# Weight loads given more steps each, the load and norm of x rebuilt, the first eight experts chosen ahead of the next eight, and two fp32 projection tiles in place of three

## The chip, the cores and the metric

The kernel runs on the 8 cores of one Trainium2 chip, two dies of four. Every core computes the 64 output tokens of its own; nothing is exchanged between cores. The metric is the device time of the slowest core in microseconds (us). A core has TensorE (matrix products into PSUM), VectorE, ScalarE, GpSimd and SyncE, which here only issues DMAs, and 16 DMA engines that move data between device memory and the core's on-chip memory.

## The reference

One layer of a decoder: a gated sum of two token mixers, then a product-key mixture of single-neuron experts (PEER).

```
xn = rms_norm(x, norm1_w)                                   # x (1, 512, 1024), fp32
p_rw, q_down, kv_down, k_pe, gA, gB = split(xn @ w_in)
y_a = RWKV7(p_rw)      # token shift, LoRAs, delta-rule scan over time, group norm
y_b = MLA(q_down, kv_down, k_pe)                            # 8 heads, causal softmax
h   = x + (sigmoid(gA) * y_a + sigmoid(gB) * y_b) @ w_out
hn  = rms_norm(h, norm2_w)
q   = (hn @ peer_w_query)                                   # 8 heads, 2 sides, 128 wide
sc  = q . peer_sub_keys                                     # 128 scores for each head and side
s_top, i_top = top_k(sc, 16)                                # of each side
best = top_k(all 16 x 16 sums, 16);  expert = 128 * i + j;  g = softmax(best scores)
out = h + sum over the 128 experts of g * gelu(hn . peer_u[expert]) * peer_v[expert]
```

The scan, the attention and the experts are 4 x 16 rounds for each core: heads are folded in two, so that 128 partitions hold 64 tokens times 2 head halves.

## The kernel before, in words

The program is written out by hand for each engine; semaphores order it, and an engine runs its list strictly in order. There are two phases.

**The trunk** (up to 281 us on core 2). x comes transposed, as eight blocks of 128 channels by 512 tokens. VectorE multiplies each by the norm's weight (line 1175, tile `xw`), ScalarE squares it (line 941), VectorE adds the squares (lines 1178 to 1182), TensorE sums them over partitions with `ones` out of the constants (line 489) and spreads the inverse root over rows (line 471); VectorE makes `xn` of it (line 1193). The combined projection is 21 tiles of `w_in`. The first three, `PLAIN` (wa, k0, k1), are multiplied in fp32 on `xw`, before the norm is known, and scaled behind (lines 1265 to 1267). The others take fp16 halves: each weight tile is split in a high half on ScalarE (line 932) and a low half on VectorE (line 1166), x likewise (lines 948, 1196, and 1515 on GpSimd), and TensorE adds three products (line 465). The weights stream through three slots, `ring`. Small LoRA products (lines 533, 534) stand between tiles k2 and r0 and between r0 and k3.

Then come the chunk products of the delta rule and a blockwise triangular inverse: 20 groups of products `first_product` (line 601; each adds one to `x_done`), with the matching second products two groups behind and parts of the attention beside them. Meanwhile SyncE loads the gates' weights, `w_gate`, eight blocks in two halves of 512 KB: `paced_gate_load(f, n)` issues the halves at `x_done` n and n + 1, and SyncE's list is in order, so that a half also waits for all that stands ahead of it, such as `level_ready`, which GpSimd completes at the end of its masks. After the inverse the scan goes over 8 chunks (line 852 is in each chunk), with attention and gate products in its gaps, then the output projections.

**The experts** (from 281 us). Query products (line 1588), their transposition (1598) and the scores (1607) are made for four rounds of heads, `l`. ScalarE copies the scores out of PSUM (line 1673) and VectorE takes the best 16 of either side, adds them in pairs and takes the best 16 of 256 (`best_of`, lines 1705 to 1709), and turns their positions into rows of the expert table (lines 1728 to 1736), which adds one to `picks_ready`. GpSimd then issues 64 indirect DMAs, `picks`, each of which gathers one row of 8 KB (`peer_u` and `peer_v` of the expert) for each of the 128 partitions, 1 MB in all (line 1782), into 19 slots; a slot is free again when TensorE has used its row. VectorE takes the dot product of each row (line 1762), ScalarE the gelu, VectorE the weight (line 1755), and TensorE adds the weighted second half (line 1642).

## Time and profile before

| | us |
|---|---|
| median of 3 runs (512.0 to 512.64) | 512.18 |
| the profiled execution's own time | 514.8 |
| its span on the slowest core, core 2 | 512.9 |
| spans of the 8 cores | 502.5 to 512.9 |
| busy on core 2: TensorE, VectorE, ScalarE, GpSimd | 381.2, 307.5, 147.1, 122.0 |

The page shows one execution on the slowest core. Its parts are the busy time of each engine, the span in 40 slices of 12.8 us (busy tenths, the clock granted to TensorE in tenths, and the DMA engines' share), the DMA queues, the chain of waits that ended last, the costliest groups of instructions, and the DMA issues. Beside it stand answers of the trace: timelines of one engine, the issues of DMAs, windows with busy times, and the same for other cores. Rows of the second slice line read from left to right; slice 24 begins at 307.7 us. In a timeline `[2.20 <-issue]` is idle time just before the row in which the engine waited for nothing that the profile shows. The DMA queues named "instruction" on the page's third part move 0.49 and 0.10 MB in 30 and 12 packets: they are the program itself, fetched while it runs.

### The profile page before, as it was taken

How to read it: one execution, taken by the hardware profiler on the slowest of the kernel's cores; microseconds unless marked ns; L12 is line 12 of the kernel's file. 1: busy time of each engine (PE TensorE's matmuls, PEld its weight loads, DVE VectorE, ACT ScalarE, POOL GpSimd, SP SyncE). 2: the span in 40 equal slices, each digit the busy share in tenths (PEclk: the TensorE clock that was granted, in tenths of full speed). 3: DMA queues.
4: the chain of work that ended last, by engine and by line, in shares of the span. 5: the costliest groups of instructions: out<-in, count | busy, mean ns of one | idle time of the engine just before them, and what ended most of it. 6: DMA issues, size and time to landing. Idle time of an engine off the chain costs nothing. (4 is left out here: it accounts for less than half of the span.)

```text
span 512.9 us, 9202 instructions; the slowest of 8 cores (502.5 to 512.9 us)
## 1 busy us (share of the span) xinstructions
PE 381.2 (74%) x3744; PEld 173.9 (34%) x3744; DVE 307.5 (60%) x671; ACT 147.1 (29%) x319; POOL 122.0 (24%) x125
## 2 busy tenths in 40 slices
PE   1998979898799588889986884256566656666656
PEld 0554434477457366635432432011111111111111
DVE  2587959957733578456542398998444444454444
ACT  3268792434456444212120211311000000000000
POOL 3860000001691000000000036437443333440000
PEclk9998989988999755699999887669655555555556
DMA  8734233113426543152799419999999999999994
GB/s 227 244 116 134 82 124 118 47 44 87 134 84 179 154 132 98 56 194 90 257 295 317 191 47 309 335 344 343 344 345 343 307 344 346 338 342 349 339 317 168
DMA packets 21642, 111.10 MB, mean 217 GB/s; under 512 B 2624, under 2 KB 3008, under 8 KB 12512
## 3 DMA queue, kind: packets, MB, share of 16 engines
q0 software_dynamic: 9504, 67.11, 38.4%
q1 hardware_dynamic: 11680, 43.17, 26.4%
q8 instruction: 30, 0.49, 0.4%
q10 hardware_dynamic: 416, 0.23, 0.2%
q14 instruction: 12, 0.10, 0.1%
HBM read 110.24 MB, written 0.26 MB: 215 GB/s over the span
## 5 line engine op out<-in xcount | busy, mean ns | idle before, releaser
L1642 PE MATMUL ps<-arena 128*64 128x512 f32 x256 | 112.5, 977 | 73.2 <-DVE arena L1755 71.7
L1762 DVE CUSTOM_DVE_ANT_0 arena<-arena 128x1024 f32<-128x1024 f32 x64 | 78.5, 1226 | 78.0 <-DMA arena<-in_peer_uv_dram,arena 77.8
L1782 POOL DMA_INDIRECT arena<-in_peer_uv_dram,arena x62 | 68.8, 1109 | 225.0 <-DVE arena L1736 146.4
L1642 PEld LDWEIGHTS ps<-arena 128*64 128x64 f32 x256 | 20.3, 191 | 166.0 <-issue 166.0
L1681 ACT ACTIVATE arena<-arena 128x1 f32<-128x1 f32 x64 | 13.0, 203 | 160.5 <-DVE arena L1762 159.4
L465 PE MATMUL ps<-arena 128*128 128x65 f16 (+2 forms) x408 | 52.1, 288 | 5.5 <-DVE arena L1166 5.5
L1528 POOL TENSOR_TENSOR arena<-arena,consts 128x512 f32<-128x512 f32 x20 | 25.7, 1316 | 93.4 <-PE ps L509 76.2
L465 PEld LDWEIGHTS ps<-arena 128*128 128x128 f16 (+1 forms) x408 | 26.4, 100 | 34.4 <-issue 9.6
L601 PE MATMUL ps<-arena 64*64 64x64 f32 x1152 | 29.4, 267 | 11.3 <-issue 4.9
L601 PEld LDWEIGHTS ps<-arena 64*64 64x64 f32 x1152 | 26.1, 176 | 23.6 <-issue 14.7
L481 PE MATMUL ps<-arena 128*128 128x512 f32 x48 | 22.9, 632 | 10.3 <-DVE arena L1175 10.3
L1392 DVE TENSOR_TENSOR arena<-ps,arena 128x512 f32<-128x512 f32 x16 | 11.1, 692 | 28.3 <-PE ps L601 28.2
L1166 DVE SCALAR_TENSOR_TENSOR arena<-arena 128x1024 f16<-128x1024 f32 (+1 forms) x18 | 20.4, 1133 | 9.4 <-ACT arena L932 9.4
L1106 ACT ACTIVATE arena<-ps 128x512 f32<-128x512 f32 x20 | 11.9, 596 | 37.5 <-PE ps L601 33.1
L1755 DVE TENSOR_SCALAR arena<-consts,arena 128x64 f32<-128x64 f32 x64 | 19.9, 311 | 0.0
L932 ACT ACTIVATE arena<-arena 128x1024 f16<-128x1024 f32 (+1 forms) x18 | 17.5, 977 | 3.8 <-DMA arena<-in_w_in_dram 3.8
L1588 PE MATMUL ps<-arena 128*64 128x512 f32 x64 | 17.8, 707 | 0.0
L1041 ACT ACTIVATE arena<-arena 64x256 f32<-64x256 f32 x40 | 16.6, 415 | 3.9 <-DVE arena L1328 3.2
L799 PE MATMUL ps<-arena 128*64 128x512 f32 x64 | 16.8, 613 | 0.0
L481 PEld LDWEIGHTS ps<-arena 128*128 128x128 f32 x48 | 9.5, 204 | 21.3 <-DVE arena L1175 11.7
L581 PE MATMUL ps<-arena 64*64 64x64 f32 x256 | 13.0, 268 | 2.4 <-DVE arena L1439 2.3
L581 PEld LDWEIGHTS ps<-arena 64*64 64x64 f32 x256 | 11.7, 178 | 8.0 <-issue 8.0
(310 smaller groups left out, 543.7 us busy)
## 6 DMA issues: line engine op xcount, KB each, us to landing
arena<-in_w_in_dram SPq DMA_DIRECT2D x19, 512.0 KB, 3.5
arena<-in_w_gate_dram SPq DMA_DIRECT2D x16, 512.0 KB, 4.8
arena<-in_w_q_dram SPq DMA_DIRECT2D x8, 1024.0 KB, 17.3
arena<-in_w_out_dram SPq DMA_DIRECT2D x8, 512.0 KB, 5.3
arena<-in_xT_dram SPq DMA_DIRECT2D x8, 256.0 KB, 7.3
arena<-in_mla_w_o_dram SPq DMA_DIRECT2D x4, 512.0 KB
arena<-in_rw_w_o_dram SPq DMA_DIRECT2D x4, 512.0 KB
arena<-in_peer_uv_dram,arena POOLq DMA_INDIRECT x66, 46.8
```

The lines of the kernel that those rows point to most:

```text
L465: last = pe.matmul(ps[0:m, bank_of(name), 0:cols.stop - cols.start], w[:, part_of(name), f, 0:m], xs[:, f, cols], start=f == 0 and w is w_ ...
L481: last = pe.matmul(ps[:, bank_of(TILES[n])], ring[n % NRAW][:, f], xw[:, f], start=f == 0, stop=f == KT - 1)
L581: last = pe.matmul(ps[HALF[e], bank_, q * C:(q + 1) * C], stationary[HALF[e], s_at + q], moving[HALF[e], m_at + q], start=True, stop=True)
L601: last = pe.matmul(ps[out, bank_ + b, i * C:(i + 1) * C], stationary[rows, s_at + q], moving[rows, m_at + q], start=True, stop=True)
L932: act.activation(w_hi[:, part_of(name), :, 0:tile_m(name)], tile_raw(name), ACT.Copy, scale=SCALE).then_inc(w_hi_ready, 1)
L1166: dve.scalar_tensor_tensor(w_lo[:, part_of(name), :, 0:m], tile_raw(name), SCALE, w_hi[:, part_of(name), :, 0:m], ALU.mult, ALU.subtract). ...
L1528: pool.tensor_tensor(group(dst, g), group(AabT, g), level_mask(f"level{level}_t", slice(0, P), GP), ALU.mult).then_inc(level_ready, 1)
L1588: last = pe.matmul(ps[HALF[b], 1 + l % 2], hwT[:, i, HALF[b]], k.w_q[l][b][:, i], start=i == 0, stop=i == 3)
L1642: last = pe.matmul(ps[HALF[b], 5 + b], weights[:, j % 4], rows[s][:, D + b * T:D + (b + 1) * T], start=False, stop=j == PICKS - 1)
L1755: dve.tensor_scalar(weights[:, j % 4], fold, acts[:, j:j + 1], gates[:, j:j + 1], ALU.mult, ALU.mult).then_inc(weight_ready, 1)
L1762: dve.tensor_tensor_reduce(junk, rows[s][:, 0:D], xrep, 1.0, 0.0, ALU.mult, ALU.add, dots[:, j:j + 1]).then_inc(dot_done, 1)
L1782: pool.indirect_dma_start(rows[s], None, io["peer_uv"], bass.IndirectOffsetOnAxis(ap=index[:, j:j + 1], axis=0)).then_inc(row_ld[s], 16)
```

## The change

It makes six edits.

1. x is loaded in four DMAs of two blocks in place of eight, and the first weight tile in two halves between them. ScalarE multiplies the odd blocks by the norm's weight, VectorE the even ones, and neither waits for the positions' load any more. TensorE starts with two and a half matmuls on zeros (`warm`).
2. `PLAIN` is wa and k0; k1 becomes a tile in fp16 halves, and moves behind gd0 and gd1. One step of k0 in place of two stands ahead of the spreading of the inverse root, and ScalarE's splitting of the first tiles comes between the halves of x in place of ahead of them.
3. The gate halves are issued at `x_done` 7 and 8, 9 and 10, 11 and 12, 13 and 14, 16 and 17, 18 and 19, in place of 4 to 7 (held back by `level_ready`), 8 to 11, 13, 14, 17, 18; the mask at 15 in place of 12.
4. The load of the own rows of x goes behind the last gate half, and `mla_w_o` is issued one block per chunk of the scan in place of two at every second.
5. In the first round of heads VectorE reads the scores in PSUM itself, and the rows of the best eight experts are made before the second eight are looked for; GpSimd waits for eight and for eight.
6. The rows of both sides are made in one operation each in place of one for either side.

```diff
-TILES = "wa k0 k1 gd0 gd1 k2 r0 k3 r1 kv0 r2 kv1 r3 v0 kpe v1 q0 v2 q1 v3 q2".split()
+TILES = "wa k0 gd0 gd1 k1 k2 r0 k3 r1 kv0 r2 kv1 r3 v0 kpe v1 q0 v2 q1 v3 q2".split()
 NARROW = ["kpe", "gd1"]
-PLAIN = ["wa", "k0", "k1"]
+PLAIN = ["wa", "k0"]
...
+    warm = k.view(0, [T])
...
-            def x_load(n):
-                sp.dma_start(x[:, n], io["xT"][n * P:(n + 1) * P, :]).then_inc(x_ld[n // 2], 16)
+            def x_load(pair):
+
+                rows = io["xT"][2 * pair * P:2 * (pair + 1) * P, :].rearrange("(n p) t -> p n t", p=P)
+                sp.dma_start(x[:, 2 * pair:2 * pair + 2], rows).then_inc(x_ld[pair], 16)
 
             def w_load(n):
                 sp.dma_start(ring[n % NRAW], io["w_in"][n]).then_inc(w_ld[n % NRAW], 16)
 
-            for n in range(2):
-                x_load(n)
-            w_load(0)
-            for n in range(2, KT):
-                x_load(n)
+            x_load(0)
+            for half in range(2):
+                part_ = slice(half * KT // 2, (half + 1) * KT // 2)
+                sp.dma_start(ring[0][:, part_], io["w_in"][0][:, part_]).then_inc(w_first_ld[half], 16)
+                x_load(1 + half)
+            x_load(3)
...
-                if n >= NPL:
+                if n >= NRAW:
...
-            paced_gate_load(2, GR)
-            paced_gate_load(3, GR + 2)
+            paced_gate_load(2, 7)
+            paced_gate_load(3, 9)
...
-            paced_gate_load(4, 2 * GR)
+            paced_gate_load(4, 11)
...
-            paced_gate_load(5, 2 * GR + 2)
-            sp.wait_ge(x_done, 3 * GR)
+            paced_gate_load(5, 13)
+            sp.wait_ge(x_done, 15)
             sp.dma_start(mask, io["mask"]).then_inc(mask_ld, 16)
             for b in range(2):
                 sp.dma_start(k.norm2_rows[HALF[b]], io["norm2_rows"][b:b + 1].to_broadcast([C, T])).then_inc(mask_ld, 16)
-            paced_gate_load(6, 3 * GR + 1)
-            sp.wait_ge(x_done, 3 * GR + 3)
-            sp.dma_start(k.x_own, io["x_own"]).then_inc(up_ld, 16)
-            paced_gate_load(7, 4 * GR + 1)
+            paced_gate_load(6, 16)
+            paced_gate_load(7, 18)
             sp.wait_ge(x_done, 5 * GR)
             sp.wait_ge(tt_out, NX + GR)
+            sp.dma_start(k.x_own, io["x_own"]).then_inc(up_ld, 16)
             for j in range(RT):
-                if j % 2 == 0:
-                    sp.wait_ge(sa_done, j // 2 + 1)
+                sp.wait_ge(sa_done, j // 2 + 1)
...
-                        pe.wait_ge(xw_ready, f + 1)
-                    if f == 0:
+                        pe.wait_ge(xw_odd_ready if f % 2 else xw_ready, f // 2 + 1)
+                    if n == 0 and f % (KT // 2) == 0:
+                        pe.wait_ge(w_first_ld[f // (KT // 2)], 16)
+                    elif n and f == 0:
                         pe.wait_ge(w_ld[n % NRAW], 16)
                     last = pe.matmul(ps[:, bank_of(TILES[n])], ring[n % NRAW][:, f], xw[:, f], start=f == 0, stop=f == KT - 1)
                 if f == KT - 1:
                     last.then_inc(tile_done, 1)
 
+            pe.wait_ge(warm_ready, 1)
+            for cols in (T, T, T // 2):
+                pe.matmul(ps[:, 0, 0:cols], warm[:, 0:P], warm[:, 0:cols], start=True, stop=True)
             project_plain(0, range(KT))
             pe.wait_ge(small_ld, 16)
             pe.wait_ge(total_ready, 1)
             for t in range(TT):
                 last = pe.matmul(ps[:, 0, t:t + 1], total[:, (KT - 1) % 2, t * P:(t + 1) * P], ones[:, 0:1], start=True, stop=True)
             last.then_inc(ss_done, 1)
-            project_plain(1, range(2))
+            project_plain(1, range(1))
             pe.wait_ge(rinv_ready, 1)
             for t in range(TT):
                 last = columns_of(small[:, t:t + 1], ps[:, 7, t * P:(t + 1) * P])
             last.then_inc(rstd_done, 1)
-            project_plain(1, range(2, KT))
-            project_plain(2, range(KT))
+            project_plain(1, range(1, KT))
...
-                act.wait_ge(x_ld[n // 2], 32)
+                act.wait_ge(x_ld[n // 2], 16)
+                if n % 2 == 0:
+                    act.activation(xw[:, n + 1], x[:, n + 1], ACT.Copy, scale=k.vec("norm1_w", n + 1)).then_inc(xw_odd_ready, 1)
                 act.activation(sq[:, n], x[:, n], ACT.Square).then_inc(sq_ready, 1)
             act.wait_ge(ss_done, 1)
             act.activation(small[:, 4:8], ps[:, 0, 0:TT], ACT.Sqrt, scale=1.0 / D, bias=k.eps[:, 0:1]).then_inc(rt_ready, 1)
-            for n in range(NPL, NPL + NPART - 1):
-                split_hi(n)
             for n in range(KT):
                 act.wait_ge(xn_ready, n + 1)
                 act.activation(x_hi[:, n], xn[:, n], ACT.Copy).then_inc(hi_ready, 1)
+                if n in (2, 4):
+                    split_hi(NPL + n // 2 - 1)
...
+            dve.memset(warm, 0.0).then_inc(warm_ready, 1)
             dve.memset(raw[:, 0:1], 0.0).then_inc(pad_ready, 1)
             dve.memset(k.eps[:, 0:1], EPS).then_inc(pad_ready, 1)
             dve.memset(k.eps[:, 1:2], GN_EPS)
-            dve.wait_ge(vec_ld, 16 * (1 + TT))
+            dve.wait_ge(vec_ld, 16)
             for n in range(KT):
-                dve.wait_ge(x_ld[n // 2], 32)
-                dve.tensor_scalar(xw[:, n], x[:, n], k.vec("norm1_w", n), None, ALU.mult).then_inc(xw_ready, 1)
+                if n % 2 == 0:
+                    dve.wait_ge(x_ld[n // 2], 16)
+                    dve.tensor_scalar(xw[:, n], x[:, n], k.vec("norm1_w", n), None, ALU.mult).then_inc(xw_ready, 1)
...
-                if n in (4, 6):
-                    split_lo(NPL + n // 2 - 2)
+                if n in (5, 7):
+                    split_lo(NPL + (n - 5) // 2)
...
-                if l >= 2:
-                    pe.wait_ge(sc_out, l - 1)
+                if l == 2:
+                    pe.wait_ge(picks_ready, 1)
+                if l == 3:
+                    pe.wait_ge(sc_out, 1)
...
-                act.wait_ge(sc_done, l + 1)
-                act.activation(sc[:, l].rearrange("p s n -> p (s n)"), ps[:, 3 + l % 2, 0:2 * NK], ACT.Copy).then_inc(sc_out, 1)
-                if l == 0:
+                if l:
+                    act.wait_ge(sc_done, l + 1)
+                    act.activation(sc[:, l].rearrange("p s n -> p (s n)"), ps[:, 3 + l % 2, 0:2 * NK], ACT.Copy).then_inc(sc_out, 1)
+                else:
...
+            def rows_of(l, first, n):
+
+                at_, own = slice(first, first + n), slice(l * TOPK + first, l * TOPK + first + n)
+                grid = [P, 2, n, TOPK]
+                link(dve.tensor_scalar(pos[:, 0, at_], best_i[:, at_], 4, None, ALU.logical_shift_right))
+                link(dve.tensor_scalar(pos[:, 1, at_], best_i[:, at_], 15, None, ALU.bitwise_and))
+                link(dve.tensor_copy(posf[:, :, at_], pos[:, :, at_]))
+                link(dve.tensor_tensor(hit[:, :, at_], posf[:, :, at_].unsqueeze(3).to_broadcast(grid), iota.to_broadcast(grid), ALU.is_equal))
+                link(dve.tensor_tensor(hit[:, :, at_], hit[:, :, at_], keyf.unsqueeze(2).to_broadcast(grid), ALU.mult))
+                link(dve.tensor_reduce(picked[:, :, at_], hit[:, :, at_], AX.X, ALU.add))
+                link(dve.scalar_tensor_tensor(index_f[:, own], picked[:, 0, at_], float(NK), picked[:, 1, at_], ALU.mult, ALU.add))
+                dve.tensor_copy(index[:, own], index_f[:, own]).then_inc(picks_ready, 1)
...
-                dve.wait_ge(sc_out, l + 1)
-                best_of([(sc[:, l, s], top[:, s], top_i[:, s], rest[:, s]) for s in range(2)])
+                if l:
+                    dve.wait_ge(sc_out, l)
+                    lists = [sc[:, l, s] for s in range(2)]
+                else:
+                    dve.wait_ge(sc_done, 1)
+                    lists = [ps[:, 3, s * NK:(s + 1) * NK] for s in range(2)]
+                best_of([(lists[s], top[:, s], top_i[:, s], rest[:, s]) for s in range(2)])
...
+                    rows_of(l, 0, TOPK)
+                else:
+
+                    best_of([(cand, best, best_i, cand_rest)], slice(0, 2))
+                    rows_of(l, 0, TOPK // 2)
+                    best_of([(cand, best, best_i, cand_rest)], slice(2, 5))
+                    dve.tensor_scalar(gates[:, own], best, best[:, 0:1], None, ALU.subtract).then_inc(gate_in, 1)
+                    rows_of(l, TOPK // 2, TOPK // 2)
...
-                if j % TOPK == 0:
-                    pool.wait_ge(picks_ready, j // TOPK + 1)
+                if j == 0:
+                    pool.wait_ge(picks_ready, 1)
+                if j == TOPK // 2:
+                    pool.wait_ge(picks_ready, 2)
+                if j and j % TOPK == 0:
+                    pool.wait_ge(picks_ready, j // TOPK + 2)
```

On VectorE, the first round of heads from the pairwise sums on. Before:

```order
L1722 TENSOR_TENSOR arena<-arena 128x256
L1705 MAX arena<-arena 128x8
L1706 MAX_INDEX arena<-arena 128x8
L1707 MATCH_REPLACE arena<-arena 128x256
L1708 MAX arena<-arena 128x8
L1709 MAX_INDEX arena<-arena 128x8
L1726 TENSOR_SCALAR arena<-arena 128x16
L1728 TENSOR_SCALAR arena<-arena 128x16
```

And in the changed kernel (`arena` is the on-chip memory):

```order
L1722 MAX arena<-arena 128x8
L1723 MAX_INDEX arena<-arena 128x8
L1738 TENSOR_SCALAR arena<-arena 128x8
L1739 TENSOR_SCALAR arena<-arena 128x8
L1740 CAST arena<-arena 128x2x8
L1741 TENSOR_TENSOR arena<-arena,consts 128x2x128
L1742 TENSOR_TENSOR arena<-arena 128x2x128
L1743 TENSOR_REDUCE arena<-arena 128x2x8
L1744 SCALAR_TENSOR_TENSOR arena<-arena 128x8
L1745 CAST arena<-arena 128x8
L1724 MATCH_REPLACE arena<-arena 128x256
```

The replacement and all that finds the second eight (line 1724 on, 1707 before) now stand behind the first eight rows.

On TensorE, from the first instruction to the norm. Before, with the semaphores each waits for:

```order
L481 MATMUL ps<-arena 128x512 [waits trunk_w_ld0,trunk_xw_ready]
L481 MATMUL ps<-arena 128x512 [waits trunk_xw_ready] x7
L489 MATMUL ps<-consts,arena 128x1 [waits trunk_total_ready,trunk_small_ld]
L489 MATMUL ps<-consts,arena 128x1 x3
L481 MATMUL ps<-arena 128x512 [waits trunk_w_ld1]
L481 MATMUL ps<-arena 128x512
L471 MATMUL ps<-consts,small 128x128 [waits trunk_rinv_ready]
```

And in the changed kernel (line 492 is the zeros, 486 the plain tiles, 497 the sum, 474 the spreading):

```order
L492 MATMUL ps<-arena 128x512 [waits trunk_warm_ready]
L492 MATMUL ps<-arena 128x512
L492 MATMUL ps<-arena 128x256
L486 MATMUL ps<-arena 128x512 [waits trunk_w_first_ld0,trunk_xw_ready]
L486 MATMUL ps<-arena 128x512 [waits trunk_xw_odd_ready]
...
L486 MATMUL ps<-arena 128x512 [waits trunk_w_first_ld1,trunk_xw_ready]
...
L497 MATMUL ps<-consts,arena 128x1 [waits trunk_total_ready,trunk_small_ld]
L497 MATMUL ps<-consts,arena 128x1 x3
L486 MATMUL ps<-arena 128x512 [waits trunk_w_ld1]
L474 MATMUL ps<-consts,small 128x128 [waits trunk_rinv_ready]
```

The sum of squares still waits for the constants (`small_ld`) as well as for the total; one plain step is left between it and the spreading.

On SyncE, behind the last gate halves. Before:

```order
L398 DMA arena<-in_mask_dram 128x512 [waits trunk_x_done]
L400 DMA arena<-in_norm_rows_dram 64x512 x2
L366 DMA arena<-in_w_gate_dram 128x1024 [waits trunk_x_done] x2
L403 DMA arena<-in_x_own_dram 128x512 [waits trunk_x_done]
L366 DMA arena<-in_w_gate_dram 128x1024 [waits trunk_x_done] x2
L410 DMA arena<-in_mla_w_o_dram 128x1024 [waits trunk_sa_done,trunk_tt_out,trunk_x_done]
```

And in the changed kernel:

```order
L403 DMA arena<-in_mask_dram 128x512 [waits trunk_x_done]
L405 DMA arena<-in_norm_rows_dram 64x512 x2
L371 DMA arena<-in_w_gate_dram 128x1024 [waits trunk_x_done] x4
L410 DMA arena<-in_x_own_dram 128x512 [waits trunk_tt_out,trunk_x_done]
L413 DMA arena<-in_mla_w_o_dram 128x1024 [waits trunk_sa_done] x4
```

The order of the gate loads is the same; what moves is the count of `x_done` each waits for, which the diff shows, and the own rows of x.

## Rows read from the trace of the kernel before

**Rows 1.** The page's part 2: busy tenths of the DMA engines in 40 slices.
```profile
DMA  8734233113426543152799419999999999999994
```

**Rows 2.** First gather in the timelines of GpSimd, cores 2 and 7: start, us, engine line op.
```profile
302.71 1.19 POOL L1782 DMA_INDIRECT arena<-in_peer_uv_dram,arena  x1 [146.42 <-DVE arena L1736]
...
292.75 1.18 POOL L1782 DMA_INDIRECT arena<-in_peer_uv_dram,arena  x1 [136.28 <-DVE arena L1736]
```

**Rows 3.** Spans of cores 2, 5 and 7: us from first to last instruction.
```profile
core 2: 512.9 us, clock 0.773
...
core 5: 512.9 us, clock 0.776
...
core 7: 502.5 us, clock 0.813
```

**Rows 4.** Matmuls of line 601 in the timelines of TensorE, cores 2, 2, 5, 5, 7: [idle before <-releaser].
```profile
168.10 0.82 PE L601 MATMUL ps<-arena 64*64 64x64 f32 x35 [2.20 <-issue]
...
175.44 1.55 PE L601 MATMUL ps<-arena 64*64 64x64 f32 x46 [2.69 <-issue]
...
168.87 0.82 PE L601 MATMUL ps<-arena 64*64 64x64 f32 x35 [1.93 <-issue]
...
175.63 0.92 PE L601 MATMUL ps<-arena 64*64 64x64 f32 x46 [1.16 <-issue]
...
172.57 0.92 PE L601 MATMUL ps<-arena 64*64 64x64 f32 x46 [1.32 <-issue]
```

**Rows 5.** Windows of cores 2, 2 and 7: us, engines' busy us (x), PEclk, DMA share, GB/s.
```profile
166.00:168.00 2.00, 0.00 (x0) 0.00 (x0) 0.00 (x0) 0.00 (x0) 0.00 (x0) 1.00 0.70 250
...
174.00:212.00 38.00, 31.42 (x666) 23.01 (x667) 25.36 (x40) 15.96 (x32) 0.00 (x0) 0.50 0.30 96
...
174.00:203.00 29.00, 20.45 (x650) 15.61 (x651) 24.17 (x39) 15.46 (x32) 0.00 (x0) 0.88 0.39 120
```

**Rows 6.** Timeline of SyncE's DMA issues, core 2: the burst of gate loads.
```profile
156.32 1.56 SPq L366 DMA_DIRECT2D arena<-in_w_gate_dram  x3
```

**Rows 7.** Weight loads of line 852, cores 2 and 7: duration ns min/median/max, first and last start us.
```profile
L852 PEld LDWEIGHTS ps<-arena x128: 129/135/223, 213.6 to 258.4; 64*64 64x64 f32 x128
...
L852 PEld LDWEIGHTS ps<-arena x128: 129/134/135, 203.0 to 248.4; 64*64 64x64 f32 x128
```

**Rows 8.** Timelines of ScalarE and of VectorE, core 2: the first head's choice.
```profile
291.91 0.38 ACT L1673 ACTIVATE arena<-ps 128x256 f32<-128x256 f32 x1 [7.40 <-PE ps L1607]
...
297.00 0.09 DVE L1707 MATCH_VALUE_LOAD arena<-arena 128x8 f32 x1
...
298.66 0.17 DVE L1728 TENSOR_SCALAR arena<-arena 128x16 uint32<-128x16 uint32 x1
...
300.66 0.42 DVE L1732 TENSOR_TENSOR arena<-arena,consts 128x256 f32<-128x256 f32 x1
...
302.03 0.18 DVE L1735 SCALAR_TENSOR_TENSOR arena<-arena 128x16 f32<-128x16 f32 x1
```

**Rows 9.** The beginning, core 2: SyncE and DMA issue (last column us to landing), VectorE.
```profile
6.46 0.71 SPq L342 DMA_DIRECT2D consts<-in_consts_dram  x1
...
consts<-in_consts_dram SPq DMA_DIRECT2D x1, 872.0 KB, 11.5
...
17.63 0.77 DVE L1180 TENSOR_TENSOR arena<-arena 128x512 f32<-128x512 f32 x1
...
22.54 0.69 DVE L1193 TENSOR_TENSOR arena<-arena,ps 128x512 f32<-128x512 f32 x1 [2.24 <-PE ps L471]
```

**Rows 10.** The projections, core 2: TensorE and ScalarE.
```profile
22.34 12.18 PE L481 MATMUL ps<-arena 128*128 128x512 f32 x28
...
84.18 5.35 PE L465 MATMUL ps<-arena 128*128 128x512 f16 x24
...
40.65 1.04 ACT L932 ACTIVATE arena<-arena 128x1024 f16<-128x1024 f32 x1
...
46.95 1.21 PE L465 MATMUL ps<-arena 128*128 128x65 f16 x24
```

36 lines of the change are left out of this document (16 added, 20 removed).

## The prediction

> **What bounds the kernel now.** I read the slice lines first. From slice 24 to slice 38 the DMA line stands at 9 in every slice [rows 1], and nothing else in the page is so full for so long: the gathers of the expert rows fill the DMA engines to the end. So I asked when they begin. Core 2 issues its first gather at 302.71, core 7 at 292.75 [rows 2], and their spans end at 512.9 and 502.5 [rows 3]: 210.2 and 209.7 us after it. The last 40% of the kernel is therefore a block of fixed length, and a core ends 210 us after its first gather. What an edit is worth is how far it moves that first gather on the slowest core; cores 2 and 5 are equally slow [rows 3].
>
> The first gather stands at the end of a chain with no slack: inverse, scan, output projections, queries, and VectorE's choice for the first heads. Then I asked why core 7 is 10 us ahead. The first weight load of line 852, where the scan begins, is at 213.6 on core 2 and 203.0 on core 7 [rows 7], 10.6 apart, and the gathers are 10.0 apart: the whole difference between the cores arises before the scan. It is in the inverse. There TensorE stops twice in the middle of a group of equal products, after 29 and after 18 of 64, with "issue" as the releaser: 2.20 and 2.69 us on core 2, 1.93 and 1.16 on core 5, the second one 1.32 on core 7 [rows 4]. During the first stop, 166 to 168 us, no engine of core 2 does anything while the DMA engines are 0.70 busy [rows 5]. What they carry is gate weights: SyncE issued three halves from 156.32 on, within 1.56 us, when `level_ready` let it go [rows 6], and more behind them. A stop at the same place of the program on every core, with data for every operand present, while a burst drains, is the next piece of the program waiting behind the burst. Behind these stops TensorE's granted clock on core 2 is 0.50, the 1.2 GHz level, from 174 to 212; on core 7 it is 0.88 on the mean from 174 to 203 [rows 5].
>
> The Trainium skill (Runtime: NRT & Kernel Launch, Instruction fetch mechanics) says that an engine's sequencer fetches the next block of its program over a DMA queue of its own while it works on the present one, and that the cost is mostly hidden. The trace agrees on the queue and differs on the cost, 4.89 us on core 2 [rows 4]. By that rule the third edit would be worth nothing; that is rival two.
>
> **A, the first eight experts earlier.** Three pieces leave the path ahead of the first gather. ScalarE's copy of the scores: 0.38 [rows 8]. The third to fifth stage of the choice among 256, and the gates: from 297.00 to 298.66, so 1.66 [rows 8]. The rows of the second side: the operations before were 256 elements wide for one side, and two sides of eight experts are 256 elements too, so three of six operations go, from 300.66 to 302.03, 1.37 [rows 8]. Sum 3.41. VectorE now reads the scores in PSUM with six operations. No row has such a read, so I bound it: at least nothing, at most as much as the copy that it saves, 0.38. I take nothing, since the scores are read as often as before and the same widths are read; the ends are 3.0 and 3.4. Behind the eight GpSimd must not run dry: in that time VectorE needs the 1.66 and another set of rows (298.66 to the end of the row of 302.03 and one more small operation, less 1.37, about 2.4), 4.1 in all, and eight gathers of 1 MB hold the DMA engines some 24 (64 in 210 less the start and the tail). The second eight come 0.8 later than now and wait for nobody. The later rounds save a little on VectorE, under the gathers: nothing.
>
> The Trainium skill (Perfetto Trace Analysis, Optimizing Scalar/DVE Operations) puts VectorE's fixed cost at about 60 ns on on-chip memory and 125 ns on PSUM. Six reads would then cost 0.4 us, an estimate from that page, and A would be 3.0. No row here reads scores that way.
>
> **B, the beginning and the projections.** VectorE's adding of squares ends at 17.63 + 0.77 = 18.40 and the spread norm reaches it at 22.54 [rows 9]. Without the wait for the positions, and with half of `xw` on ScalarE, I put the total at 16.6. But the sum over partitions needs the constants too, and they land at 6.46 + 11.5 = 17.96 [rows 9]; the bytes ahead of them in the queue are the same. So only 0.44 of 1.8 is had; the constants are late next. One plain step less stands ahead of the spreading: 28 matmul records in 12.18 are 14 steps of 0.87 [rows 10]. `xn` starts 1.3 earlier.
>
> k1 costs 8 x 0.87 = 6.96 on TensorE now and 5.35 as fp16 tile [rows 10], 1.6 less, but it takes a split of 1.04 on ScalarE and 1.2 on VectorE and stands behind the halves of x. k0's seven steps cover only about 6 us of the 10 that the halves of x need, so TensorE idles some 4 us that k1 filled. And the split of k2 now takes the place behind the sine and tanh tables that r0's has, which starts at 40.65 [rows 10]. Moved by what goes ahead of it (3.1: the 1.3, and VectorE's 2 us of waiting for ScalarE), it starts at 37.5, its low half is there at 39.9, k2 ends at 45.2 and the LoRA products at 47.1. Now r0 starts at 46.95 [rows 10]. B is 0. The ends: the whole 1.3 gets through, or TensorE, idle in the gap, falls to its lower level under k2, which I price by the LoRA products, 3.2 at that level before 46.95 where they would take 1.9: 1.3 more. The zeros run before any data is there and cost nothing.
>
> **C, the gate loads apart.** At `x_done` 7 and on, one half per group, at most two halves are in flight where the program's next piece is fetched, in place of four or five. With nothing left of its two stops core 2 gains 4.89, core 5 only 1.93 + 1.16 = 3.09 [rows 4]. The slowest of eight counts, and that would be core 5. I take 3.0, with 0.1 left of the stops, and no gain of clock: one core in eight that falls to 0.50 as core 2 does [rows 5] is enough to decide the time. The ends are a gain of 10.6, if the slowest core comes to core 7's 203.0 [rows 7], and nothing.
>
> The other loads (edit four, mask, own rows) move behind work that does not wait for them: the DMA line has 5, 2 and 7 in slices 17 to 19, where the `w_b` and `w_a` blocks fall [rows 1], so there is room. If it were gone the output projection would wait for four blocks, 2 MB, some 6 us at the gathers' rate. I count nothing.
>
> **Sum.** 3.4 + 0 + 3.0 = 6.4. The profiled execution took 514.8 with a span of 512.9 [rows 3]; it becomes 508.4. The median of the runs shown is 512.18, 2.6 below it, so 505.8.
>
> **The rivals.** One: the clock stays up. The stops are what precedes the fall on core 2, and core 7 holds 0.88; against it, the groups also wait on VectorE between products, which no edit removes. The slowest core would gain about 8 in C: 512.2 - 3.4 - 8 = 500.8. Two: the stops are not the loads' doing, or another stop takes their place: C is 0, and 508.8. Three: a load in every group now meets every piece of the program. From group 12 to 19, eight groups of 64 products with their weight loads, there are about four such pieces, which now pass without a stop on core 2. At 2.69 each [rows 4] they cost 10.8, less the 4.9 that goes: 512.2 - 3.4 + 5.9 = 514.7. It decides from 2.1 us a piece; for it speaks that the loads now run to the last group, against it that one half at a time is drained before the next. Four: the whole change moves nothing, because the gathers of the eight cores share the memory and the block is longer when it begins earlier; cores 2 and 7, 10 us apart with equal blocks, speak against it.
>
> **How the numbers follow.** The forecast, 503.5 to 507.5, 0.45; rival one 0.2; rival two 0.23; rival three 0.05; four, or a sum that comes out within 0.2% for other reasons, 0.04; the rest, 0.03, is a gain above all of these. What a measurement of this kernel can tell from no change is 0.2%, 1.0 us. Faster 0.91, same 0.04, slower 0.05. For 8 in 10 I take 500.0 to 509.5, which holds the forecast, the clock's case nearly and rival two.
>
> **What would show it.** A: the first gather 3.4 us nearer to the first scores than now, no gap in the DMA line behind it, and 210 us from the first gather to the end on each core. B: the sum of squares starts within 0.2 of the constants' landing and not of VectorE's total; r0 starts within 1.3 of 46.95. C: "issue" rows in line 601's groups 8 and 10 under 1 us on every core, and no new ones above 1 us behind; the first of the scan's line 852 near 210.6 on the slowest core. Wrong it would be if the gather block came out longer than 211, if the stops stood unchanged with one half in flight, or if the slowest core's clock stayed up.

## The result, and the profile after

The changed kernel takes 510.51 us, the median of 18 runs (507.47 to 512.41), against 513.55 for the kernel before, measured beside it (18 runs, 512.0 to 516.12). The ratio is 0.9937, 95% interval 0.992 to 0.9954: 3.2 us faster, where 6.4 were forecast. 505.8 and its range, 500.0 to 509.5, both lie below the result. Some executions of any of these kernels take some per cent longer, with a lower granted clock on one die; the ratios leave them out, the medians further below do not.

Its profiled execution took 512.41 us, with a span of 510.6 on the slowest core. The lines that answer to [rows 1] and [rows 3], from the page and from the list of the cores:

```profile
PEclk8879998998999965699999798559755655555558
DMA  7834233213240656253699619999999999999995
...
core 1: 499.9 us, clock 0.804
core 2: 506.8 us, clock 0.784
...
core 5: 510.6 us, clock 0.786
...
core 7: 507.7 us, clock 0.777
```

The end of the kernel is as it was: DMA at 9 from slice 24 on. Which core is fast has changed: core 7 ended 10.4 us ahead of the slowest before and ends 2.9 ahead now, while core 1 ends 10.7 ahead. The first gather of the slowest core, from GpSimd's timeline, as in [rows 2]:

```profile
301.25 1.18 POOL L1820 DMA_INDIRECT arena<-in_peer_uv_dram,arena  x1 [139.71 <-DVE arena L1745]
```

510.6 less 301.25 is 209.4, the same block as before (210.2 and 209.7). So nearly all of the change's effect lies ahead of the first gather.

One execution differs from the next by a microsecond or two on a core, so I compare stages by the mean of the eight cores in the profiled execution. Each column is the start of a piece of work on the core's own clock: the first eighth of `xn` on VectorE, the first product of tile r0, the one product behind all projections (rk), the first weight load of the scan, the first gather.

```
                 xn    r0    r0-xn    rk     scan   gather  span
before          23.2  47.0   23.9   105.5   209.2   298.9   508.3
after           21.9  49.4   27.5   109.1   209.5   296.4   504.9
```

Three of the numbers can be set beside the prediction at once. From the query products to the first gather it was 19.1 us and is 15.8: A, 3.3. From the first product of line 601 (now 608) to the scan it was 75.1 and is 71.8: 3.3, the place of C. And rk is 3.6 later, where B had been put at nothing. What is left is small: from the scan to the query products it is 0.5 longer, and the block of gathers is 208.5 in place of 209.4 on the mean; neither was followed up.

### The profile page after: what moved, and what is told of

Same layout as the page of the kernel before. It is cut to its first block and busy times, and to the rows that moved or that the text cites. A ratio compares the mean times of both kernels' runs of the same rounds, so it can differ in the third digit from the quotient of the medians.

```text
span 510.6 us, 9227 instructions; the slowest of 8 cores (499.9 to 510.6 us)
## 1 busy us (share of the span) xinstructions
PE 378.3 (74%) x3758; PEld 172.5 (34%) x3758; DVE 306.0 (60%) x663; ACT 150.5 (29%) x324; POOL 121.5 (24%) x125
## 3 DMA queue, kind: packets, MB, share of 16 engines
q1 hardware_dynamic: 11760, 43.17, 27.5%
## 5 line engine op out<-in xcount | busy, mean ns | idle before, releaser
L1658 PE MATMUL ps<-arena 128*64 128x512 f32 x256 | 108.5, 941 | 76.2 <-DVE arena L1789 73.4
L468 PE MATMUL ps<-arena 128*128 128x512 f16 (+2 forms) x432 | 60.4, 300 | 10.8 <-DVE arena L1176 6.9
L468 PEld LDWEIGHTS ps<-arena 128*128 128x128 f16 (+1 forms) x432 | 29.9, 102 | 43.9 <-issue 16.5
L608 PE MATMUL ps<-arena 64*64 64x64 f32 x1152 | 27.8, 253 | 9.8 <-DVE arena L1405 5.4
L608 PEld LDWEIGHTS ps<-arena 64*64 64x64 f32 x1152 | 24.3, 162 | 21.3 <-issue 13.4
L1176 DVE SCALAR_TENSOR_TENSOR arena<-arena 128x1024 f16<-128x1024 f32 (+1 forms) x19 | 22.0, 1158 | 11.3 <-ACT arena L939 11.3
L1405 DVE TENSOR_TENSOR arena<-ps,arena 128x512 f32<-128x512 f32 x16 | 10.9, 684 | 24.3 <-PE ps L608 24.2
L1116 ACT ACTIVATE arena<-ps 128x512 f32<-128x512 f32 x20 | 11.9, 596 | 32.5 <-PE ps L608 28.0
L486 PE MATMUL ps<-arena 128*128 128x512 f32 x32 | 17.2, 690 | 2.3 <-DMA arena<-in_w_in_dram 2.3
L939 ACT ACTIVATE arena<-arena 128x1024 f16<-128x1024 f32 (+1 forms) x19 | 18.6, 978 | 0.0
L806 PE MATMUL ps<-arena 128*64 128x512 f32 x64 | 16.8, 613 | 0.0
L1602 PE MATMUL ps<-arena 128*64 128x512 f32 x64 | 16.5, 661 | 0.0
L588 PE MATMUL ps<-arena 64*64 64x64 f32 x256 | 12.9, 266 | 2.8 <-DVE arena L1452 2.6
L588 PEld LDWEIGHTS ps<-arena 64*64 64x64 f32 x256 | 11.6, 177 | 8.4 <-issue 8.3
L1036 ACT ACTIVATE arena<-ps,small 128x512 f32<-128x512 f32 (+2 forms) x13 | 6.6, 508 | 25.9 <-PE ps L468 25.9
## 6 DMA issues: line engine op xcount, KB each, us to landing
arena<-in_w_in_dram SPq DMA_DIRECT2D x18, 512.0 KB, 4.0
arena<-in_w_gate_dram SPq DMA_DIRECT2D x16, 512.0 KB, 4.8
arena<-in_w_out_dram SPq DMA_DIRECT2D x8, 512.0 KB, 5.1
arena<-in_xT_dram SPq DMA_DIRECT2D x4, 512.0 KB, 8.4
arena<-in_mla_w_o_dram SPq DMA_DIRECT2D x4, 512.0 KB
arena<-in_rw_w_o_dram SPq DMA_DIRECT2D x4, 512.0 KB
```

The lines of the kernel that those rows point to most:

```text
L468: last = pe.matmul(ps[0:m, bank_of(name), 0:cols.stop - cols.start], w[:, part_of(name), f, 0:m], xs[:, f, cols], start=f == 0 and w is w_ ...
L486: last = pe.matmul(ps[:, bank_of(TILES[n])], ring[n % NRAW][:, f], xw[:, f], start=f == 0, stop=f == KT - 1)
L588: last = pe.matmul(ps[HALF[e], bank_, q * C:(q + 1) * C], stationary[HALF[e], s_at + q], moving[HALF[e], m_at + q], start=True, stop=True)
L608: last = pe.matmul(ps[out, bank_ + b, i * C:(i + 1) * C], stationary[rows, s_at + q], moving[rows, m_at + q], start=True, stop=True)
L939: act.activation(w_hi[:, part_of(name), :, 0:tile_m(name)], tile_raw(name), ACT.Copy, scale=SCALE).then_inc(w_hi_ready, 1)
L1176: dve.scalar_tensor_tensor(w_lo[:, part_of(name), :, 0:m], tile_raw(name), SCALE, w_hi[:, part_of(name), :, 0:m], ALU.mult, ALU.subtract). ...
```

## Where B went wrong, as the trace shows it

TensorE's timeline of core 3 from 24 us on (start, us, line, products, and idle time before them with its releaser), of the changed kernel:

```profile
24.70 1.88 PE L486 MATMUL ps<-arena 128*128 128x512 f32 x4
27.08 0.48 PE L468 MATMUL ps<-arena 128*128 128x65 f16 x9 [0.51 <-DVE arena L1176]
28.19 0.25 PE L468 MATMUL ps<-arena 128*128 128x65 f16 x3 [0.62 <-POOL arena L1529]
28.74 0.25 PE L468 MATMUL ps<-arena 128*128 128x65 f16 x3 [0.29 <-DVE arena L1209]
29.75 0.25 PE L468 MATMUL ps<-arena 128*128 128x65 f16 x3 [0.76 <-POOL arena L1529]
31.23 0.32 PE L468 MATMUL ps<-arena 128*128 128x65 f16 x3 [1.23 <-ACT arena L956]
32.53 13.93 PE L468 MATMUL ps<-arena 128*128 128x65 f16 x75 [0.97 <-POOL arena L1529]
```

and the same stretch of the kernel before:

```profile
23.19 12.18 PE L481 MATMUL ps<-arena 128*128 128x512 f32 x28
35.21 7.19 PE L465 MATMUL ps<-arena 128*128 128x65 f16 x72
44.56 0.67 PE L533 MATMUL ps<-arena 64*128 64x512 f32 x1 [2.16 <-DVE arena L1267]
```

Before, the last 16 records of the 28 (k1, 7 us) ran while the halves of x were made, and gd0, gd1 and k2, 72 products, then took 7.19 without a stop. Now gd0, the first half-precision tile, waits for x six times, 4.4 us in all, and what follows the last eighth is the end of gd0, gd1, k1 and k2: 13.93. Behind the gap the clock is down, as the windows of core 3 show (columns: busy us of each engine, then the granted clock, DMA share, GB/s):

```profile
28.00:32.00 4.00, 1.08 (x12) 0.67 (x12) 3.09 (x5) 2.40 (x4) 2.06 (x3) 0.86 0.61 240
32.00:36.00 4.00, 3.47 (x32) 2.22 (x33) 3.77 (x5) 3.86 (x11) 2.11 (x3) 0.50 0.29 98
36.00:40.00 4.00, 4.00 (x16) 1.63 (x15) 3.54 (x6) 3.99 (x6) 0.00 (x0) 0.79 0.10 39
```

The granted clock was 0.50 for a time between 30 and 40 us on all eight cores of this execution, and 1.00 throughout that stretch on all eight before. So there were two candidates for the loss: the lower clock, and k1's place on the path, whatever the clock.

The same stretch hides a third thing, on VectorE. From the first `xn` to its last low half of x, its wait for ScalarE fell from 2.1 us to 0.2 on the mean, as forecast, but its own operations there grew from 9.1 to 10.3 us. GpSimd makes every second low half of x (line 1515, now 1529). Core 2 before, and then changed:

```profile
28.39 1.22 DVE L1166 SCALAR_TENSOR_TENSOR arena<-arena 128x1024 f16<-128x1024 f32 x1
...
28.43 2.20 POOL L1515 TENSOR_TENSOR arena<-arena 128x512 f16<-128x512 f32 x1 [0.90 <-ACT arena L948]
```

```profile
26.98 1.16 POOL L1529 TENSOR_TENSOR arena<-arena 128x512 f16<-128x512 f32 x1 [0.91 <-ACT arena L956]
...
27.13 2.08 DVE L1176 SCALAR_TENSOR_TENSOR arena<-arena 128x1024 f16<-128x1024 f32 x1
```

Whichever of the two starts second takes longer by about the time that the first still runs. In the kernel before no low half on VectorE, of x or of a weight tile, started under one of GpSimd's; in the changed kernel 22 on the eight cores do, and each ends the same 0.28, 0.55 or 1.08 us (by its size) after GpSimd's has ended.

A second fall of the clock is visible at 78. The two big tiles behind the kk2 sum, of the kernel before and after, core 3:

```profile
69.09 7.77 PE L465 MATMUL ps<-arena 128*128 128x512 f16 x48 [2.17 <-DVE arena L1166]
77.25 5.34 PE L465 MATMUL ps<-arena 128*128 128x512 f16 x24 [0.39 <-DVE arena L1166]
```

```profile
69.69 6.09 PE L468 MATMUL ps<-arena 128*128 128x512 f16 x48 [2.18 <-DVE arena L1176]
77.85 7.03 PE L468 MATMUL ps<-arena 128*128 128x512 f16 x24 [2.07 <-DVE arena L1176]
```

Both pay about 1.7 us for a spell at the lower clock. Before, it fell into the first group (7.77 for 6.08), and the wait behind it shrank from 2.08 to 0.39, so it was free on five cores of eight. After, it falls into the second group (7.03 for 5.34) on seven cores of eight (one before), with nothing behind it to shrink.

## The experiments

Ratios are to the kernel before, run beside each; its median drifted from 513.3 to 517.6 between the four groups of runs, so ratios and not medians are compared, and a difference of ratios from two groups is known to some 0.3% at best. The times of one column go from the profiled execution.

### One part at a time

The kernel before with the picks alone (A):

> The kernel before with one part of the change alone: the first eight picks earlier (ScalarE's copy of the first scores gone, the choice among 256 in two halves, both sides' rows in one operation). Theory (each part gives what its own stretch shows, and the beginning takes it back): from the query products to the first gather 15.8 us on the mean in place of 19.1, as in the whole change, the block from the first gather to the end about 209 as before, time 3.3 us under the kernel before. Rival (the block of gathers is longer when it begins earlier): first gather 3.3 earlier and the time less than 1 us better. Stretches ahead of the queries as before: product rk at 105.5 on the mean.

Measured: 0.994, 0.9919 to 0.9962; from the queries to the first gather 15.6 on the mean, block 208.8, rk 105.0, scan 208.8. A is worth 3.1 us alone and passes through whole.

The loads alone (C), and with them the mask and the own rows. (The `mla_w_o` loads of edit four do not change: the waits come out as the first and first, second and second count of `sa_done` in both kernels, and only the own rows now stand ahead of them.)

```diff
-            paced_gate_load(2, GR)
-            paced_gate_load(3, GR + 2)
+            paced_gate_load(2, 7)
+            paced_gate_load(3, 9)
...
-            paced_gate_load(6, 3 * GR + 1)
+            paced_gate_load(6, 16)
```

> The kernel before with the loads of SyncE alone spread (gate weights, mask, own rows, first block of the output weights). Theory: TensorE's issue stops in the middle of line 601's groups, 2.20 and 2.69 us on core 2 before, stay under 1.6 us, the stretch from the first of line 601's products to the scan takes 71.8 us on the mean of the cores in place of 75.1, and the time is 3.3 us better than before. Rival (the stops depend on when the program reaches the piece, so that without the 3.6 us by which the changed kernel's beginning is late they meet a load again): the stretch stays above 74 us and the time is within 1 us of before. Second rival (the gain is only the clock's later fall, which the late beginning brings): stops gone, stretch above 74.

Measured: 0.992, 0.9903 to 0.9938. From line 601's first product to the scan 72.5 in place of 75.1 (71.8 had been expected), and the longest "issue" stop in that stretch is 0.95 us. Summed from 128 to 212 us and averaged over the cores, idle time with "issue" as its releaser went from 3.1 us to 0.3. Both rivals fall: the stops are gone with the beginning untouched, and the stretch is under 74. The clock has little part in it: on core 2 it is 0.69 from 174 to 212, against 0.50 in [rows 5], but on the mean of the cores 0.64 against 0.62:

```profile
174.00:212.00 38.00, 28.63 (x626) 20.89 (x626) 27.69 (x46) 15.09 (x31) 0.00 (x0) 0.69 0.49 148
```

That the stops are waits for the program itself, which the prediction argued, the DMA records show. Queue 8, "instruction", moves the program in packets of 16 KB, mostly 3 to 9 us apart. Between 110 and 212 us there are 62 stops of TensorE over 0.5 us with "issue" as releaser in seven kernels (before, changed, A, C and B alone, A with C, and the changed one with three plain tiles), and each of the 62 ends 1.1 to 1.6 us after such a packet has landed. On core 2 before, the packet ahead of the first stop does not start until 165.28, behind the burst; with the loads apart it starts at 161.45. The queues of core 2 from 157 to 165 us, before and with the loads apart:

```profile
q1 hardware_dynamic: 467, 1.74, 83.3%
```

```profile
q1 hardware_dynamic: 288, 1.05, 37.7%
q8 instruction: 1, 0.02, 0.7%
```

The beginning and the projections alone (B):

> The kernel before with the beginning rebuilt and two fp32 tiles in place of three, without the other two parts. Theory: this part alone costs what the two others give: r0's first product at 49.4 on the mean in place of 47.0, product rk at 109.1 in place of 105.5, time 3 to 4 us above the kernel before. Rival (the stretch behind it absorbs the delay, as the waits of the inverse change with the phase): rk at 109 but the scan's first product at 209 as before, and the time within 1 us of before.

Measured: 1.0123, with the wide interval 1.0053 to 1.0193; r0 at 48.0, rk at 107.1, both later than before (47.0 and 105.5), though by less than the 49.4 and 109.1 expected; here xn began at 20.8. The scan's first load is at 208.7, the mean span 508.7: this one execution shows no loss at the end. The ratio rests on two runs, 513.96 and 516.82, so that B alone costs is likely, not shown. The phase does matter in this execution: with no load moved, line 601's stretch is 73.4 in place of 75.1 and the idle time with "issue" 1.8 in place of 3.1, so part of B's delay is given back in the inverse.

A and C without B:

> The kernel before with the picks and the loads changed, its beginning and its three plain tiles as they were. Theory (the two parts add up, and the new beginning is what took the rest): 0.994 x 0.992 = 0.986 of the kernel before, 7 us less, so 3 to 4 us under the changed kernel; rk at 105, scan at 206, first gather at 292. Rival (both gains are the same gain, cut at a common bound in the gathers): ratio no better than 0.992.

Measured: 505.87, ratio 0.9815, 0.9783 to 0.9847; rk 104.9, scan 206.1, first gather 292.2, mean span 501.9. The changed kernel is 0.9937, so by the ratios B costs it 1.2%, 6.3 us; by rk it is 4.2, by the medians 4.6, and by the mean span of the profiled executions 3.0. The gain of A and C is also 0.5% more than the 0.986 of the two apart, which stays open. That B costs is clear, its price is 3 to 6 us. Spans of the profiled execution, slowest and fastest core:

```profile
core 1: 506.2 us, clock 0.783
core 2: 499.5 us, clock 0.798
```

### The two edits inside B

The changed kernel with its third plain tile back:

```diff
-TILES = "wa k0 gd0 gd1 k1 k2 ...
-PLAIN = ["wa", "k0"]
+TILES = "wa k0 k1 gd0 gd1 k2 ...
+PLAIN = ["wa", "k0", "k1"]
             project_plain(1, range(1, KT))
+            project_plain(2, range(KT))
```

> The changed kernel with k1 an fp32 tile again, in its old place behind k0 (three plain tiles); x's beginning as rebuilt, picks and loads as changed. Theory (the gap on TensorE under the halves of x, which k1 covered, costs: lower clock from 32 to 38 us and the late k2): granted clock 1.00 from 24 to 42 us on every core, the LoRA products' first at 43 in place of 47.5, rk at 104.2 to 105 in place of 109.1, time 4 to 5 us under the changed kernel and 7 to 8 under the kernel before. Rival (the beginning's new order of ScalarE and VectorE is what costs, not the missing tile): rk stays above 108 and the time within 1 us of the changed kernel.

Measured: 505.79, ratio 0.9832, 0.9807 to 0.9857; r0 at 44.1, rk at 103.7, mean span 499.9. TensorE of core 0:

```profile
21.58 12.18 PE L486 MATMUL ps<-arena 128*128 128x512 f32 x28
33.60 7.04 PE L468 MATMUL ps<-arena 128*128 128x65 f16 x72
41.38 0.66 PE L541 MATMUL ps<-arena 64*128 64x512 f32 x1 [0.74 <-DVE arena L1281]
```

No gap under x, 0.74 us of waiting ahead of the LoRA products in place of 2.08, and these 2.4 us earlier than on core 0 before. The rival falls: the new order of ScalarE and VectorE is not the loss. Clock 1.00 from 24 to 42 held on seven cores of eight; core 3 was still at 0.50 to 26, a fall that began at 19, where TensorE had waited for the constants.

The other way round, x's beginning as it was and only the tile changed:

> The kernel before with picks and loads changed and two plain tiles in place of three (k1 in half precision behind gd1), x's beginning as it was. Theory (the two edits of the beginning have opposite signs; the missing tile is the loss): first xn to r0 at 27 to 29 in place of 23.5, r0 at 50 to 52, time 4 to 6 us above the kernel with picks and loads alone (0.9815 of the kernel before), so 0.991 to 0.994. Rival (the loss is in the new order of ScalarE and VectorE, the splits between the eighths): r0 within 1.5 of 46.6 and 0.983 to 0.985.

Measured: 513.74, ratio 0.9969, 0.9942 to 0.9996. First xn to r0 27.3 in place of 23.5, r0 at 52.0, rk at 111.0. Set beside 0.9815 the tile costs 1.5%. The four kernels that have A and C in common:

```
                                xn    r0    r0-xn    rk    scan   span   ratio
old beginning, three tiles     23.1  46.6   23.5   104.9  206.1  501.9  0.9815
new beginning, three tiles     22.0  44.1   22.1   103.7  204.3  499.9  0.9832
old beginning, two tiles       24.7  52.0   27.3   111.0  210.6  507.5  0.9969
new beginning, two (changed)   21.9  49.4   27.5   109.1  209.5  504.9  0.9937
```

So B holds two edits of opposite sign. The rebuilt beginning brings r0 2.4 and 2.6 us forward in the two pairs; the missing tile puts it back by 5.3 or 5.4. (Counted from xn the tile costs 3.8 with the old beginning and 5.4 with the new one; with the old one and two tiles x itself came late in that execution.) In time the missing tile costs 5 to 8 us, and the rebuilt beginning with three tiles gives nothing that the intervals show, though rk is 1.2 and the scan 1.8 earlier.

### Is it the clock?

Unused products on the constants, laid into the waits for the eighths of x, keep TensorE busy:

```diff
+            def fill(bank_, count):
+                for _ in range(count):
+                    pe.matmul(ps[:, bank_, 0:P], ident, ident, start=True, stop=True)
...
                     if n == NPL:
+                        if f >= 1:
+                            fill(0, 4)
                         pe.wait_ge(hi_ready, f + 1)
```

> The changed kernel with four products of 128 columns on the constants, results unused, ahead of each wait for a further eighth of x in the first half-precision tile (28 in all, some 0.13 us each at full clock, 3.6 us in a gap of 3.9). Theory one (the low clock behind the gap is most of the loss): granted clock 1.00 from 24 to 60 us, the 48 products of k1 and k2 take 10.7 in place of 12.3, r0 at 47.8 in place of 49.4, time 1.5 us under the changed kernel. Theory two (the gap itself and k1 behind it are the loss, the clock only goes with them): clock 1.00 but r0 within 0.5 of 49.4. In neither does r0 come to 44, where three plain tiles put it.

Measured: 510.54, ratio 0.9911, 0.9871 to 0.9951. The clock stood at 1.00 on all eight cores from 24 to 60 us, and r0 still came 27.4 after xn. Part of that is the filling itself: four take about 1.0 us (0.25 each, not the 0.13 expected), more than most of the waits, and the last three products of gd0 began 13.5 us after xn on core 3 in place of 11.9. So it could not tell the theories apart, and ten products did it better:

> The changed kernel with ten unused products of 128 columns in place of twenty-eight, laid only where TensorE stood longest for an eighth of x: one ahead of the fourth, two, four and three ahead of the sixth, seventh and eighth (0.27 us each in a row, idle there 0.62, 0.76, 1.23 and 0.97). The first eighth of xn to r0 was 27.5 us in the changed kernel and 27.4 with twenty-eight, which held the clock and delayed the first tile by 1.6. Theory one (low clock costs 1.6 us there): clock 1.00 from 24 to 60, xn to r0 25.8 to 26.2, time 1 to 2 us under the changed kernel. Theory two (the clock is no cost, since another engine bounds k1 and k2): clock 1.00 and the distance at 27.4. In neither is it the 22.1 to 23.5 of three plain tiles.

Measured: 512.52, ratio 0.995, 0.9926 to 0.9974, no better than the changed kernel. Not all cores held the clock: four had 1.00 from 24 to 60, four a spell at the lower level between 30 and 36. On core 0, which held it:

```profile
33.90 6.38 PE L473 MATMUL ps<-arena 128*128 128x65 f16 x51
41.40 5.34 PE L473 MATMUL ps<-arena 128*128 128x512 f16 x24 [1.12 <-DVE arena L1181]
```

gd0's end, gd1 and k1 are done at full clock, and then TensorE stands for 1.12 us until VectorE has k2's low half (line 1181 there), at 41.40. On the mean r0 came 27.1 after xn, and 27.0 on the four cores whose clock held. Theory one, 25.8 to 26.2, falls: the clock hides behind something that is due at almost the same moment. k2's split stands behind the sine and tanh tables. Moved ahead of them, without and with the ten products:

```diff
             split_hi(NPL + 2)
+            split_hi(NPL + 3)
             act.wait_ge(ang_ready, 2)
...
             split_lo(NPL + 2)
+            split_lo(NPL + 3)
```

> The changed kernel with k2's split into high and low halves moved ahead of ScalarE's sine and tanh tables (it stands behind them, and the kernel with ten unused products, whose clock held, waited 1.1 to 1.6 us for it), no unused products. Two bounds in parallel (TensorE at its lower clock reaches k2 just when the split does): removing one alone moves little, so first xn to r0 stays within 0.5 of 27.5 us, clock 0.50 from 32 to 37 as before. If the split alone were the bound: 26.0 to 26.5.

> The same with the ten unused products in the waits for the eighths of x, so that both bounds go. Two bounds: first xn to r0 at 25.5 to 26.0 on cores whose clock holds, 1.4 less than with the products alone (27.06 on the mean), rk at 106, time 1 to 2 us under the changed kernel, and still 3 or more above the one with three plain tiles. Rival (a third bound, ScalarE's or VectorE's turn behind the split, as the tables and VectorE's mixes now come 1 to 2.4 us later): 26.8 or more, because the LoRA products wait for the tanh.

Measured, without: xn to r0 27.5, clock at 0.50 in the stretch as before; its times (513.59 to 525.85) are too few and too far apart for a ratio, so only the profile is used. With: 27.7, ratio 0.9936, 0.9902 to 0.9971. The rival holds: there is a bound in what stands behind the split, though it is not the tanh. Core 0 of the second:

```profile
35.41 1.23 DVE L1182 SCALAR_TENSOR_TENSOR arena<-arena 128x1024 f16<-128x1024 f32 x1 [0.84 <-ACT arena L944]
...
41.71 0.46 DVE L1295 SCALAR_TENSOR_TENSOR arena<-ps,small,arena 128x64 f32<-128x64 f32 x2
...
42.04 5.35 PE L473 MATMUL ps<-arena 128*128 128x512 f16 x24 [1.69 <-DVE arena L1295]
```

k2's low half is ready at 36.6 and k2 begins at 42.04. It waits for gd0's token shift (line 1295), which frees the bank of PSUM that k2 writes: there are three such banks, gd0, gd1 and k1 have them, and k2 is the fourth. gd0's shift stands behind ScalarE's tables and VectorE's six operations on wa and k0, and the earlier split has pushed all of these back. Counted from the first `xn`, on the mean of the cores:

```
                                 k1 done   k2's low half   gd0's shift   k2 begins
changed                            20.4        19.6            18.1         20.3
with ten products                  19.1        19.6            18.1         19.9
with both, split moved             18.8        15.1            20.4         20.5
```

(The end of a product is modelled, so the next can begin a little before it.) In the changed kernel TensorE itself, at its lower clock, holds k2; the split is ready 0.7 us earlier and the bank 2.2 us earlier, and the bank becomes the bound only because the split was moved ahead of gd0's shift. So removing the clock alone gives 0.4 us and moving the split as well takes it back. With three plain tiles k2 is the third, with a bank of its own and its split ahead of the tables. Whether an order exists in which all three are gone, and r0 comes 26 after xn, was not tried.

### The second fall

Products ahead of the waits for kv1 and v0, first twelve each, in the changed kernel and with three tiles:

> As the one before, with 12 such products also ahead of the two waits for VectorE's splits of kv1 and v0 (2.18 and 2.08 us of idle TensorE at 68 to 80 us; 12 take 1.6). Theory: the clock's fall that sits in v0 (7.03 us in place of 5.34, on seven cores of eight) goes, the distance from the kk2 sum to rk is 40.7 on every core in place of 42.4, and rk is at 105.7 in place of 109.1. Rival (the fall comes with something other than TensorE's idle time and only moves): the distance stays 42.4 on most cores.

> Three plain tiles on the rebuilt beginning, with the 12 products ahead of the waits for kv1 and v0. Theory: no core shows 7.03 or 7.77 us in these tiles, rk 0.8 us earlier than with three plain tiles alone, where five cores of eight had the fall exposed, and 0 to 1.5 us less time. Rival: the fall moves into the next tiles behind and the time is that of three plain tiles (0.983 of the kernel before).

Measured: 0.993 (0.9899 to 0.9961) and 0.9825 (0.9792 to 0.9858), both as without them. No core of the sixteen shows 7.03 or 7.77 any more, but the idle time ahead of both tiles is 0.0: twelve are too many, and the delay eats most or all of the gain (kk2 to rk 41.1 in both, where three tiles alone have 41.1 and the changed kernel 41.6; rk of the first at 108.1 and not 105.7). With seven, in the changed kernel:

> The changed kernel with seven such products ahead of the waits for kv1 and v0 (1.9 us in waits of 2.18 and 2.08; twelve had taken 3.2 and filled the waits over). Theory: no core has 7.03 us in v0, the distance from the kk2 sum to rk is 40.0 to 40.3 on the mean in place of 41.6, time about 1.3 us under the changed kernel. Rival (the fall moves to a tile behind): distance at 41 or more.

```profile
68.89 6.10 PE L474 MATMUL ps<-arena 128*128 128x512 f16 x48 [0.33 <-DVE arena L1182]
...
77.05 5.35 PE L474 MATMUL ps<-arena 128*128 128x512 f16 x24 [0.41 <-DVE arena L1182]
```

Measured: kk2 to rk 40.0 on every core, where the changed kernel has 41.6: the whole of the exposed fall. Time 510.96, ratio 0.9914, 0.9886 to 0.9942, which is 1.2 us under 0.9937 and inside the intervals.

### A version that beats both

Three plain tiles, the rebuilt beginning, A and C, seven products in each late wait, and k0's first step in the wait for the constants:

```diff
             project_plain(0, range(KT))
+            project_plain(1, range(1))
             pe.wait_ge(small_ld, 16)
...
-            project_plain(1, range(1))
+            project_plain(1, range(1, 2))
```

> Three plain tiles on the rebuilt beginning, picks and loads as changed, with k0's first step moved ahead of the wait for the constants (0.87 us in an idle of 1.2), its second where the first was, and seven unused products ahead of the waits for kv1 and v0. Theory: 0.9 us earlier at r0, clock 1.00 from 16 to 28 on every core, kk2 to rk at 40.2, so rk at 102 in place of 103.7 and a time 1 to 2 us under that with three plain tiles (0.983 of the kernel before), 0.980. Rival (what is gained ahead of the inverse is lost in it, as rebuilding the beginning gained 1.2 us at rk over the old one and nothing in time): 0.982 to 0.984.

```profile
18.18 1.05 PE L504 MATMUL ps<-consts,arena 128*128 128x1 f32 x8 [0.40 <-DMA consts<-in_consts_dram]
```

Measured: 504.56, ratio 0.9788, 0.9754 to 0.9822, the fastest of all; rk at 101.3 on the mean. The wait for the constants is 0.40 (1.18 on core 5 of the changed kernel), and the clock is 1.00 from 16 to 60 us on every core, where with three tiles alone two cores had fallen at 19 and 20. By the ratio it is 10.9 us under the kernel before; over three tiles alone (0.9832) the gain is 2.3 us by the ratios, with intervals that overlap.

## Why the prediction was wrong, point by point

**What bounds the kernel.** Right. From the first gather to the end it was 207.3 to 210.9 on the eight cores, and every microsecond of A reached the end.

**A, 3.4.** Right: 3.3 from the queries to the gather in the changed kernel, 0.6% alone. The open bound, six reads of the scores in PSUM, is settled by VectorE's timeline of the changed kernel, core 5: the pair of maxima takes 0.50 there, and 0.49 on the copy in the kernel before.

```profile
293.89 0.50 DVE L1722 MAX8 arena<-ps 128x8 f32<-128x128 f32 x2 [0.85 <-PE ps L1623]
294.50 0.29 DVE L1723 FIND_INDEX8 arena<-arena,ps 128x8 uint32<-128x128 f32 x1
```

The six reads cost the stage next to nothing. The Trainium skill (Perfetto Trace Analysis, Optimizing Scalar/DVE Operations) would have put 0.4 us on the six, an estimate from its figures; the trace shows some 0.01 each, and the measurement decides.

**C, 3.0.** The cause is right and the size near: 2.6 in the stretch in the kernel with it alone, and 0.8% of its time. The 3.3 in the changed kernel are not C's alone, since B alone shortens the stretch by 1.7; that they fit 3.0 so well is in part luck. The sign that I had asked for, no "issue" row above 1 us in line 601's groups, was missed on two cores: 1.40 at 184 on core 1 and, on the slowest, in place of 1.93 and 1.16 [rows 4],

```profile
188.47 0.58 PE L608 MATMUL ps<-arena 64*64 64x64 f32 x9 [1.53 <-issue]
```

The rule of the Trainium skill (Runtime: NRT & Kernel Launch, Instruction fetch mechanics), by which fetching is mostly hidden, would have made C nothing; the loads apart give 4 us by the ratio, and each stop ends behind an instruction packet, so behind a burst it is not hidden here. That the clock would not stay up was right too: 0.62 on the slowest core from 174 to 212.

**B, 0: the step that failed.** Its first half held. The sum of squares starts with the constants (core 5: 18.41, and they land at 5.95 + 12.4 = 18.35), and xn starts 1.24 earlier on the mean, for 1.3 forecast. The failed step is "k2 ends 45.2 and the LoRA products at 47.1. Now r0 starts at 46.95", from which B came out as nothing. In its place, on the mean:

- k2 ends at 47.5, not 45.2. Its low half is there at 41.5, not 39.9. The forecast had ScalarE's split of k2 3.1 us ahead of where r0's was; it came 2.1 ahead (39.2 against 41.3). The 1.3 for `xn` and the 2 us of VectorE's waiting came as forecast, but 1.2 us went to VectorE's operations that started under GpSimd's. The other 0.6 is that core 2, which the forecast read, was 0.6 ahead of the mean there. The lower clock adds 0.7: TensorE reaches k2 only at 42.2. I had that as an end of the range, 1.3 us; it came on all eight cores.
- r0 therefore starts at 49.4, 2.4 later than before.
- A fall of the clock that was free before is not free now: 1.3 us between the kk2 sum and rk on the mean, with seven cores that pay it in place of one. I had not followed the idle waits behind the projections at all.

The two make the whole delay at rk, 3.6 before rounding.

The error behind the step is that two edits were given one number. I weighed the gain of the beginning against the loss of the tile, found them near each other at r0, and wrote 0. Priced apart they are −2.4 to −2.6 and +5.3 to +5.4 us at r0. The rule that would have shown it stands in the profile: k1 as a plain tile ran under VectorE's and ScalarE's work on x, where TensorE has nothing else to do, so its 7 us cost TensorE nothing (VectorE's scaling and shift of it did hold the LoRA products for 2.16), and as a half-precision tile its 5.35 stand behind that work, on the path.

**The rivals.** One (the clock stays up in the inverse) and three (a stop in every group) did not happen; two (C is nothing) is refuted by the kernel with the loads alone; four is refuted by the block's length. The true case, A and C near their forecasts and a loss in B, was held only by B's upper end of +1.3, and the loss was 3.6 at rk: 508.4 + 3.6 gives 512.0 for the profiled execution, which took 512.41.
